# One float32r pass for the decay gates of a gated-linear-attention mixer: threefold gate rows and stacked gate weights

## The chip, the cores and the metric

The kernel runs on one core of a Trainium2 chip. The metric is the device time of one execution in microseconds (us); lower is better. PE is TensorE's matmul queue, PEld its weight loads, DVE is VectorE, ACT is ScalarE, POOL is GpSimd and SP is SyncE, which only issues transfers here.

## The reference, cut to what matters

One layer on a 1024 x 1024 input: a token mixer (gated linear attention beside a spatial-gating MLP), cross-attention into 256 memory tokens, and a SwiGLU FFN, each with RMSNorm before and after. The change touches only the decay gates of the linear attention, `loga` below: 1024 tokens, rank 16 in, 256 gates out, with a bias.

```python
def gla_mixer(q, k, v, g, a_lr, w_gate_up, b_gate, onorm):
    ...
    loga = jax.nn.log_sigmoid((a_lr @ w_gate_up + b_gate).astype(jnp.float32)) / GATE_TAU
    loga = loga.reshape(B, nc, CHUNK, GLA_HEADS, GLA_DK)
    cum = jnp.cumsum(loga, axis=2)
    cum_end = cum[:, :, -1:]
    k_dec = kc * jnp.exp(cum_end - cum)
    ...
```

## The kernel before, in words

The program is written out by hand, engine by engine, with semaphores; no scheduler reorders it. Almost every large product is split: an operand is rounded to float32r (`_hi`), the rounded value is subtracted from the original to give a float32r remainder (`_lo`), and TensorE runs three passes, hi by hi, lo by hi and hi by lo, into one PSUM bank (`three`, L2065 to L2067).

All engines walk the same list `STEPS`. The stages in order: the cross-attention's weights (xk, xq, xv, xo), the mixer's queries (4 steps `q`), its keys with the gate inputs (8 steps `k`, one for each block of 128 tokens), the mixer's other products (`vg`, then `su`, in blocks p1, p2, p6, p5, p3, p7, p4), then wo, s, o and the FFN. The k stage and the first vg steps, 122 to 160 us, are where the change sits.

**One k step t.** TensorE runs 24 passes of 272 columns (`linear`): 16 columns are the gate inputs, 256 are keys. ACT scales the 16 columns by the token's rstd into `a_rows` (L1143), whose column 64 holds ones, and the keys into `resid` (L1145). Then, lagging by steps, a block's gates are made:

1. PE turns `a_rows` (`turn_gate`, L2116), one step late.
2. DVE copies the turned 128 x 128 block from PSUM to `aT` (`gate_rows`, L1568).
3. PE multiplies `aT` by `wg` (`gate`, L2125), two steps late. Both are float32, and the hardware runs the product as two passes. `wg` holds the 16 weight rows and, in row 64, the bias.
4. DVE takes min(z, 0) (L1573) and 2 min(z, 0) - z (L1574); ACT takes Exp (L1117) and Ln (L1119); DVE subtracts (L1577) and announces `loga_ready`.

Steps 2 and 4 of neighbouring blocks stand in one fixed order on DVE, which in `evac` is:

```python
                elif kind == "k":
                    if t:
                        gate_rows(t - 1)
                    if t >= 2:
                        gate(t - 2)
```

So DVE's next `gate_rows` stands behind the L1577 of an older block, and that waits for ACT's Ln. ACT does a block's Exp and Ln in order with a split of streamed weights (`s_hi` L1265, `b_hi` L1249), whose remainders DVE makes (`s_lo` L1773, `b_lo` L1740). The last two gates, t = 6 and 7, stand in vg steps 0 and 1.

From the first vg steps on, PE also makes the suffix sums of `loga` (`suffix`, L2166, L2168), one block in each vg step. `suffix(t)` waits for `suf_read`, which ACT raises with its second Exp of the block before (L1225, behind L1223). Both stand behind ACT's Ln of a later gate: block 0's behind Ln of gate 5.

Before the k stage POOL clears `wg` (L874), loads weights and bias into it (L933) and then stores score weights (L926). `mix_neg` (L1966) is a small DVE operation in the first q step, behind a MEMSET of the lower half of the partitions (L1964). DVE combines streamed inputs by `s_make` (L1759, four operations).

Of the kernel before, what the change touches and what calls it, by code (L numbers as in the profile page):

```python
# [30 lines left out]
ALU = mybir.AluOpType  # L31
# [14 lines left out]
def build(nc, x, x_t, mem, mem_t, w_in, w_a, w_gate_up, b_gate, sg_ln_g, sg_ln_b,  # L46
# [224 lines left out]
    with ctx:  # L271
# [12 lines left out]
        def place(name, shape, dt, offset):  # L284
            return nc.alloc_sbuf_tensor_at(name, shape, dt, offset=offset)
# [48 lines left out]
        raw_a = place("raw_a", [P, KT, RANK], F32, at["half"])  # L334
        tok = place("tok", [P, 2, D], F32, at["tok"])
        state = place("state", [P, 2, 2, 2, P], F32, at["tok"])
        aT = place("aT", [P, T], F32, at["tok"] + 4 * K)
        gain = place("gain", [P, D], F32, at["gain"])
        gain_ln = place("gain_ln", [P, D], F32, at["tok"] + 4 * K)
        spare = place("spare", [P, CW], F32, at["spare"])  # L340
# [9 lines left out]
        later = little("later", [P, P])  # L350
        inchunk = little("inchunk", [P, 2])
        wg = little("wg", [P, KW])
        decay = little("decay", [P, TT, 4])
        mix_neg = little("mix_neg", [P, 4])

# [121 lines left out]
        def a_psum(t):  # L477
            return ps[:, (TR + 1, U)[t % 2], 0:P]
# [109 lines left out]
        def bank(n, w=CW):  # L588
            return ps[:, n % MM_BANKS, 0:w]
# [272 lines left out]
        def _(pool):  # L862
# [66 lines left out]
            rstd_of(("mem", 0))  # L929
            rstd_of(("mem", 1))  # L930

            for r, src in ((0, w_gate_up[0]), (CHUNK, b_gate[0:1, :])):
                pool.dma_start(wg[r:r + src.shape[0], :], src).then_inc(small_landed, 16)  # L933
            at_step = {SNO["xo" if n >= 16 else "xq", n % 16 // 8, n % 8]: n for n in range(32)}
            def rows(ap):
                return ap.rearrange("j p n -> p j n")
# [13 lines left out]
            for n in range(len(STEPS)):  # L950
                if n == X_SUMMED:
                    for no in range(9):
                        pool.wait_ge(stored[no], 16 * stage_uses(no, 32))
                    pool.memset(a_rows[:, :, :], 0.0).then_inc(consts, 1)
                    pool.wait_ge(consts, 5)
                    pool.memset(a_rows[:, :, CHUNK:CHUNK + 1], 1.0).then_inc(consts, 1)
                    pool.wait_ge(consts, 6)
                    block_sum(0, 0)
                    block_sum(0, 1)
                for t in X_SQUARE.get(n, ()):  # L960
                    rstd_of(("x", t))
                if n in at_step:
                    store(at_step[n])
# [77 lines left out]
        def _(act):  # L1041
# [79 lines left out]
            def evac(n):  # L1121
                kind, b, t = STEPS[n]
                if kind in ("xk", "xv"):
                    act.wait_ge(mm_done, n + 1)
                    f = 4 * b + t + (KT if kind == "xv" else 0)
                    nc.scalar.activation(kv_hi[:, f, :], bank(n, NM), ACT.Copy).then_inc(kv_hi_done, 1)
                elif kind == "xo":
                    act.wait_ge(mm_done, n + 1)
                    m = 16 + 8 * b + t
                    if stage_uses(stage_no(m), m):  # L1130
                        act.wait_ge(stored[stage_no(m)], 16 * stage_uses(stage_no(m), m))
                    if m == 16:
                        act.wait_ge(mm_done, SNO["xv", 1, 3] + 1)
                    nc.scalar.activation(stage_of(m), bank(n), ACT.Copy,
                                         scale=mem_rstd[:, t % MT:t % MT + 1]).then_inc(free_act, 1)
                elif kind == "k":
                    act.wait_ge(mm_done, n + 1)
                    if t == 0:
                        act.wait_ge(consts, 6)
                    act.wait_ge(rstd_ready, JNO["x", t] + 1)  # L1140
                    if t >= 2:
                        act.wait_ge(a_turned, t - 1)
                    nc.scalar.activation(a_rows[:, t % 2, 0:RANK], bank(n, RANK), ACT.Copy,  # L1143
                                         scale=x_rstd[:, t:t + 1]).then_inc(a_read, 1)
                    nc.scalar.activation(resid[:, t, CW:CW + KW], bank(n)[:, RANK:RANK + KW],  # L1145
                                         ACT.Copy, scale=x_rstd[:, t:t + 1]).then_inc(free_act, 1)
                    if t >= 2:
                        gate(t - 2)
                elif kind in ("vg", "su"):
                    block_evac(n, int(kind == "su"), BLOCKS[b], t)  # L1150
                elif kind in ("wo", "o"):
                    act.wait_ge(mm_done, n + 1)
                    if b == 0:
                        act.wait_ge(xx_act, 24)
                        m = y_first(kind, t)
                        nc.scalar.activation(JUNK, bank(n), ACT.Square, scale=D ** -0.5,
                                             accum_out=ssh[:, t:t + 1]).then_inc(y_squared, 1)
                        act.wait_ge(y_squared, m)
                    else:
                        square((kind + "_y", t), [bank(n)])  # L1160
                elif kind == "s":
                    act.wait_ge(top_ready, 8 * b + t + 1)
                    dst = half[:, t, :] if b == 0 else tok[:, t % 2, 0:CW]
                    if b == 1 and t >= 2:
                        act.wait_ge(tr_done, TRNO["probs", t - 2] + 1)
                    for h in range(2):
                        ins = nc.scalar.activation(dst[:, h * NM:(h + 1) * NM], bank(n)[:, h * NM:(h + 1) * NM],
                                                   ACT.Exp, bias=top[:, t % 2, h:h + 1], scale=XD ** -0.5,
                                                   accum_out=den[:, t % 2, h:h + 1])
                        if h:  # L1170
                            ins.then_inc(free_act, 1)
                        else:
                            ins.then_inc(exp_ready, 1)
# [299 lines left out]
        def _(dve):  # L1473
# [90 lines left out]
            def gate_rows(t):  # L1564
                dve.wait_ge(a_turned, t + 1)
                if t == 0:
                    dve.wait_ge(squared, squares(("x", 7)))
                nc.vector.tensor_copy(aT[:, t * P:(t + 1) * P], a_psum(t)).then_inc(a_ready, 1)  # L1568

            def gate(t):  # L1570
                dve.wait_ge(z_done, t + 1)
# [338 lines left out]
            for n in range(len(STEPS)):  # L1910
# [53 lines left out]
                    nc.vector.memset(wsT[CHUNK:P, :, 0:CHUNK], 0.0).then_inc(ws_ready, 1)  # L1964
                if STEPS[n] == ("q", 0, 0):
                    link(nc.vector.tensor_scalar(mix_neg[:, :], pre["mix"][:, 0:4], -1.0, None, ALU.mult))  # L1966
                if STEPS[n] == ("q", 0, 2):
                    dve.wait_ge(part_landed, 16)
                    dve.wait_ge(mm_done, SNO["q", 0, 1] + 1)
                    link(nc.vector.tensor_copy(wa_hi, raw_a[:, :, :]))  # L1970
                    nc.vector.tensor_tensor(wa_lo, raw_a[:, :, :], wa_hi.bitcast(F32),
                                            ALU.subtract).then_inc(wa_ready, 1)
# [88 lines left out]
        def _(pe):  # L2061
# [55 lines left out]

            def gate(t):
                if t == 0:
                    pe.wait_ge(small_landed, 16 * 2)  # L2120
                    pe.wait_ge(consts, 7)
                elif t >= 2:
                    pe.wait_ge(z_read, t - 1)
                pe.wait_ge(a_ready, t + 1)
                nc.tensor.matmul(z_psum(t), aT[:, t * P:(t + 1) * P], wg[:, :],  # L2125
                                 start=True, stop=True).then_inc(z_done, 1)

            pe.wait_ge(consts, 1)
# [135 lines left out]
            for n, (kind, b, t) in enumerate(STEPS):  # L2264
# [62 lines left out]
                elif kind == "q":  # L2327

                    pair, hf = 1 - t // 2, t % 2
                    if t == 0:  # L2330
                        pe.wait_ge(xt_lo, KT)
                    for k in range(KT):
                        if t == 0 and k % 2 == 0:
                            pe.wait_ge(lo_split, splits(4 * c + k // 2))
                        qs, ts = slice(pair * P, (pair + 1) * P), slice(hf * CW, (hf + 1) * CW)
                        ins = three(bank(n), (w_hi[:, s, k, qs], w_lo[:, s, k, qs]),
                                    (act_hi[:, k, ts], act_lo[:, k, ts]), k == 0, k == KT - 1)
                    ins.then_inc(mm_done, 1)
                elif kind == "k":
                    if t == 0:  # L2340
                        pe.wait_ge(wa_ready, 1)
                    linear(n, t, RANK + KW, KW - RANK)
                    if t:
                        turn_gate(t - 1)
                    if t >= 2:
                        gate(t - 2)
                else:
                    first = {"wo": "mix", "s": "xn2", "o": "probs"}.get(kind)
                    if first and b == 0:
                        pe.wait_ge(tr_lo, 2 * (TRNO[first, t] + 1))  # L2350
                    linear(n, t)
# [137 lines left out]
```

## Time and profile before

| | |
|---|---|
| median of 3 executions | 1251.92 us (1251.39 to 1252.01) |
| the profiled execution, its own time | 1251.65 us |
| span inside the profiled execution | 1249.9 us |
| PE busy | 1239.3 us, 99% of the span |
| DVE, ACT, POOL busy | 63%, 45%, 19% |
| time of PE's eight gate products in the chain of waits | 0.43 us each |

The span runs from the first to the last instruction; the execution's own time is 1.75 us more. A row's start counts from the span's start. Because matmul ends are modelled and passes overlap, what one pass costs PE is read from the distance of the starts, not from its duration.

### The profile page before, as it was taken

Reading aid. Unit: us, or ns where it says so; the run is one execution under the profiler, and the core shown is the slowest. Engines: PE = TensorE matmul, PEld = TensorE weight load, DVE = VectorE, ACT = ScalarE, POOL = GpSimd, SP = SyncE. Lnnn points to the kernel's source line nnn. Section 1 sums busy time; section 2 is a strip of 40 time slices with the busy share of each in tenths; the row PEclk is TensorE's granted clock in tenths of the full one; section 3 lists DMA queues with packets and bytes.
Section 4 is the critical chain, followed back from the end, with each engine's and each line's share of the span. In section 5 each row is a group of like instructions: output and inputs, shape, how many; then the busy total and the mean of one; then the engine's idle time right before and its main releaser. Section 6 shows DMA issues by size and latency. Waiting matters only on the chain.

```text
span 1249.9 us, 17399 instructions
## 1 busy us (share of the span) xinstructions
PE 1239.3 (99%) x6456; PEld 1037.9 (83%) x6456; DVE 792.1 (63%) x1144; ACT 566.9 (45%) x1021; POOL 240.3 (19%) x362
## 2 busy tenths in 40 slices
PE   9999999999999999999999999999999999999998
PEld 8998987878888888888878888888888888888886
DVE  6862666467864653546886666767866756565646
ACT  6575546564433532435554333333333334545432
POOL 1323122040110200021200000013554545000003
PEclk9999999999999999999999999999999999999999
DMA  9989677574410211121223545556654557897723
GB/s 383 389 271 378 171 224 206 163 185 152 169 67 36 85 51 51 52 84 68 73 103 119 204 180 188 209 189 224 235 173 152 176 201 248 288 339 232 239 86 135
DMA packets 76340, 224.33 MB, mean 179 GB/s; under 512 B 9040, under 2 KB 9184, under 8 KB 76256
## 3 DMA queue, kind: packets, MB, share of 16 engines
q1 hardware_dynamic: 59040, 163.95, 37.6%
q0 software_dynamic: 15776, 54.03, 13.3%
q10 hardware_dynamic: 1440, 5.24, 1.0%
q8 instruction: 51, 0.84, 0.3%
q14 instruction: 33, 0.27, 0.1%
HBM read 171.80 MB, written 68.16 MB: 192 GB/s over the span
## 4 chain that ended last, share of the span: by engine, by line
PE 91%; DMA 4%; issue 2%; DVE 2%; ACT 1%; POOL 1%; DVEq 0%; ACTq 0%; POOLq 0%
PE ps L2065 30%; PE ps L2066 29%; PE ps L2067 29%; DMA block_su_t<-in_w_in 2%; PE ps L2096 1%; DMA raw<-in_w_xkv 1%; DMA raw<-in_w_in 1%; PE ps L2218 1%; ACT ps L1062 0%; DVE w_lo L644 0%; DMA mem_first<-in_mem_t 0%; POOL rstd L915 0%; PE ps L2125 0%; PE ps L2166 0%; ACT w_hi L635 0%
## 5 line engine op out<-in xcount | busy, mean ns | idle before, releaser
L2065 PE MATMUL ps<-w_hi,act_hi 128*128 128x512 f32 (+1 forms) x448 | 171.0, 382 | 0.0
L2067 PE MATMUL ps<-w_hi,act_lo 128*128 128x512 f32 (+1 forms) x448 | 167.9, 375 | 0.0
L2066 PE MATMUL ps<-w_lo,act_hi 128*128 128x512 f32 (+1 forms) x448 | 167.8, 375 | 0.0
L2066 PE MATMUL ps<-act_lo,w_hi 128*128 128x512 f32 x384 | 149.4, 389 | 0.0
L1801 DVE TENSOR_TENSOR w_lo<-wraw,w_hi 128x512 fp32r<-128x512 f32 x126 | 95.9, 765 | 74.2 <-ACT w_hi L1281 74.1
L2065 PE MATMUL ps<-sums_hi,w_hi 128*128 128x512 f32 x352 | 137.2, 390 | 0.8 <-issue 0.8
L2067 PE MATMUL ps<-sums_hi,w_lo 128*128 128x512 f32 x352 | 137.0, 389 | 0.0
L1281 ACT ACTIVATE w_hi<-wraw 128x512 fp32r<-128x512 f32 x126 | 78.6, 628 | 90.5 <-PE ps L2067 71.0
L2065 PE MATMUL ps<-act_hi,w_hi 128*128 128x512 f32 x296 | 115.4, 390 | 0.1
L2067 PE MATMUL ps<-act_hi,w_lo 128*128 128x512 f32 x296 | 115.2, 389 | 0.0
L1807 DVE TENSOR_TENSOR w_lo<-wraw,w_hi 128x1024 fp32r<-128x1024 f32 x53 | 69.1, 1305 | 57.5 <-ACT w_hi L1292 57.2
L2065 PE MATMUL ps<-w_hi 128*128 128x512 f32 x264 | 102.7, 389 | 0.0
L2066 PE MATMUL ps<-w_lo,w_hi 128*128 128x512 f32 x264 | 102.7, 389 | 0.0
L2067 PE MATMUL ps<-w_hi,w_lo 128*128 128x512 f32 x264 | 102.7, 389 | 0.0
L2065 PEld LDWEIGHTS ps<-w_hi,act_hi 128*128 128x128 f32 x448 | 84.1, 188 | 15.4
L2067 PEld LDWEIGHTS ps<-w_hi,act_lo 128*128 128x128 f32 x448 | 84.1, 188 | 15.2
L2066 PEld LDWEIGHTS ps<-w_lo,act_hi 128*128 128x128 f32 x448 | 84.2, 188 | 14.5
L1292 ACT ACTIVATE w_hi<-wraw 128x1024 fp32r<-128x1024 f32 x53 | 56.2, 1061 | 71.1 <-PE ps L2067 57.8
L2066 PEld LDWEIGHTS ps<-act_lo,w_hi 128*128 128x128 f32 x384 | 72.1, 188 | 14.8
L2065 PEld LDWEIGHTS ps<-sums_hi,w_hi 128*128 128x128 f32 x352 | 66.1, 188 | 15.1 <-issue 1.2
L2067 PEld LDWEIGHTS ps<-sums_hi,w_lo 128*128 128x128 f32 x352 | 66.1, 188 | 13.9
L2066 PE MATMUL ps<-sums_lo,w_hi 128*128 128x512 f32 x176 | 68.5, 389 | 0.0
(313 smaller groups left out, 2622.6 us busy)
## 6 DMA issues: line engine op xcount, KB each, us to landing
wraw<-in_w_ffn_gu SPq DMA_DIRECT2D x42, 512.0 KB, 4.3
hidden_a<-ffn POOLq DMA_DIRECT2D x44, 256.0 KB, 3.4
hidden_s<-ffn POOLq DMA_DIRECT2D x44, 256.0 KB, 2.3
wraw<-hidden_s SPq DMA_DIRECT2D x35, 256.0 KB, 3.4
wraw<-down_sums SPq DMA_DIRECT2D x31, 256.0 KB, 4.5
wraw<-in_w_ffn_down SPq DMA_DIRECT2D x27, 256.0 KB, 4.4
b_raw<-in_w_in SPq DMA_DIRECT2D x12, 512.0 KB, 5.1
block_vg_t<-in_w_in POOLq DMA_DIRECT2D x6, 1024.0 KB, 9.0
```

The costliest lines, as they stand in the source:

```text
L1281: nc.scalar.activation(w_hi[:, 1, n % RING, :], b_of(kind, i), ACT.Copy).then_inc(ring_hi, 1)
L1292: nc.scalar.activation(pair_at(m, True), pairs[n % 4], ACT.Copy).then_inc(ring_hi, 2)
L1801: nc.vector.tensor_tensor(w_lo[:, 1, n % RING, :], b_of(kind, i), w_hi[:, 1, n % RING, :].bitcast(F32), ALU.subtract).then_inc(ring_lo, 1)
L1807: nc.vector.tensor_tensor(pair_at(m, False), pairs[n % 4], pair_at(m, True).bitcast(F32), ALU.subtract).then_inc(ring_lo, 2)
L2065: nc.tensor.matmul(out_, lh, rh, start=first, stop=False, skip_group_check=onto)
L2066: nc.tensor.matmul(out_, lh, rl, start=False, stop=False, skip_group_check=onto)
L2067: return nc.tensor.matmul(out_, ll, rh, start=False, stop=last, skip_group_check=onto)
L2096: ins = nc.tensor.transpose(ps[:, bank0 + b, j * CHUNK:(j + 1) * CHUNK], s[rows, :], ident[rows, rows])
L2218: ins = nc.tensor.matmul(sg_psum(t, h), wsT[:, h, :], half[:, t, h * P:(h + 1) * P], start=True, stop=True)
```

## The change

The gate product becomes one float32r pass. The three products of a split (hi by hi, lo by hi, hi by lo) are laid on three groups of the 128 contracted rows: rows 0 to 16 hold the rounded gate inputs and a one, rows 32 to 48 the remainder of the inputs (and 1 - 1 = 0), rows 64 to 80 the rounded inputs and a one again. The weight side holds rounded weights and bias in the first two groups and their remainder in the third.

For that, ACT writes the 16 columns three times into `a_rows` (48 elements for 16), POOL sets three columns to one, POOL loads weights and bias three times, DVE's copy of the turned block becomes a rounding CAST to float32r, and behind it a second DVE operation, on partitions 32 to 63 alone, overwrites the middle group with PSUM minus rounded. `link` makes this second operation wait for the first. Once, in the second q step, DVE rounds the stacked weights into `wg_parts` and makes the third group's remainder. PE's gate waits for `wg_parts` through the k stage's first wait.

```diff
-        aT = place("aT", [P, T], F32, at["tok"] + 4 * K)
+        aT = place("aT", [P, T], F32R, at["tok"] + 4 * K)
...
+        wg_parts = little("wg_parts", [P, KW], F32R)
...
-            for r, src in ((0, w_gate_up[0]), (CHUNK, b_gate[0:1, :])):
-                pool.dma_start(wg[r:r + src.shape[0], :], src).then_inc(small_landed, 16)
+            for r in (0, 32, 64):
+                pool.dma_start(wg[r:r + RANK, :], w_gate_up[0]).then_inc(small_landed, 16)
+                pool.dma_start(wg[r + RANK:r + RANK + 1, :], b_gate[0:1, :]).then_inc(small_landed, 16)
...
-                    nc.scalar.activation(a_rows[:, t % 2, 0:RANK], bank(n, RANK), ACT.Copy,
+                    thrice = a_rows[:, t % 2, 0:96].rearrange("p (j r) -> p j r", j=3)[:, :, 0:RANK]
+                    nc.scalar.activation(thrice, bank(n, RANK).unsqueeze(1).broadcast_to([P, 3, RANK]), ACT.Copy,
                                          scale=x_rstd[:, t:t + 1]).then_inc(a_read, 1)
...
-                nc.vector.tensor_copy(aT[:, t * P:(t + 1) * P], a_psum(t)).then_inc(a_ready, 1)
+                cols = slice(t * P, (t + 1) * P)
+                link(nc.vector.tensor_copy(aT[:, cols], a_psum(t)))
+                nc.vector.tensor_tensor(aT[32:64, cols], a_psum(t)[32:64, :], aT[32:64, cols].bitcast(F32),
+                                        ALU.subtract).then_inc(a_ready, 1)
...
+                if STEPS[n] == ("q", 0, 1):
+                    dve.wait_ge(small_landed, 16 * 6)
+                    link(nc.vector.tensor_copy(wg_parts[:, :], wg[:, :]))
+                    nc.vector.tensor_tensor(wg_parts[64:96, :], wg[64:96, :], wg_parts[64:96, :].bitcast(F32),
+                                            ALU.subtract).then_inc(wa_ready, 1)
...
-                    pe.wait_ge(small_landed, 16 * 2)
...
-                nc.tensor.matmul(z_psum(t), aT[:, t * P:(t + 1) * P], wg[:, :],
+                nc.tensor.matmul(z_psum(t), aT[:, t * P:(t + 1) * P], wg_parts[:, :],
                                  start=True, stop=True).then_inc(z_done, 1)
...
-                        pe.wait_ge(wa_ready, 1)
+                        pe.wait_ge(wa_ready, 2)
```

On DVE, in the k stage, the order before is this (`s_raw` and `s_lo` belong to the streamed inputs, `resid<-ps` and the two rows behind it to the older block's gate):

```order
L1568 COPY aT<-ps 128x128
L1759 SCALAR_TENSOR_TENSOR s_raw<-s_raw,mix_neg 128x512 x4
L1568 COPY aT<-ps 128x128
L1573 TENSOR_SCALAR resid<-ps 128x256
L1574 SCALAR_TENSOR_TENSOR resid<-resid,ps 128x256
L1577 TENSOR_TENSOR resid<-resid 128x256
L1773 TENSOR_TENSOR s_lo<-s_raw,s_hi 128x2048
```

and the same place now (its L1580, L1581 and L1584 are the L1573, L1574 and L1577 of before):

```order
L1573 CAST aT<-ps 128x128
L1574 TENSOR_TENSOR aT<-ps,aT 32x128
L1766 SCALAR_TENSOR_TENSOR s_raw<-s_raw,mix_neg 128x512 x4
L1573 CAST aT<-ps 128x128
L1574 TENSOR_TENSOR aT<-ps,aT 32x128
L1580 TENSOR_SCALAR resid<-ps 128x256
L1581 SCALAR_TENSOR_TENSOR resid<-resid,ps 128x256
L1584 TENSOR_TENSOR resid<-resid 128x256
L1780 TENSOR_TENSOR s_lo<-s_raw,s_hi 128x2048
```

Nothing has changed places: each of the eight copies now has a subtraction of 32 partitions behind it, and everything else on DVE stands behind that.

On POOL, between the rstd of the memory tokens and the first store of score weights, the change has six loads where two stood:

```order
L916 TENSOR_TENSOR mem_rstd<-var,mhalf 128x1
L934 DMA wg<-in_w_gate_up 16x256
L935 DMA wg<-in_b_gate 1x16x16
L934 DMA wg<-in_w_gate_up 16x256
L935 DMA wg<-in_b_gate 1x16x16
L934 DMA wg<-in_w_gate_up 16x256
L935 DMA wg<-in_b_gate 1x16x16
L927 DMA score_weights<-stage_a_97 128x512
```

The stores of the score weights stand behind four more loads.

## Rows read from the trace of the kernel before

**Rows 1.** The page's part 1: busy time, share and instructions of each engine.
```profile
PE 1239.3 (99%) x6456; PEld 1037.9 (83%) x6456; DVE 792.1 (63%) x1144; ACT 566.9 (45%) x1021; POOL 240.3 (19%) x362
```

**Rows 2.** Who PE waited for: us in total, times, longest (six rows in all).
```profile
PE ps L2131 <- POOL ident L877: 2.0, 1, 2.0
...
PE ps L2065 <- DVE b_lo L1740: 0.4, 1, 0.4
```

**Rows 3.** The chain of waits, first and last of eight gates: start, us, what.
```profile
131.88 0.43 PE ps L2125 x2
...
157.68 0.43 PE ps L2125 x2
```

**Rows 4.** Timeline of PE, xq products: start, us, line, operation (17 starts apart).
```profile
39.95 0.28 PE L2065 MATMUL ps<-kv_hi,w_hi 128*128 128x256 f32 x1
...
41.98 0.28 PE L2067 MATMUL ps<-kv_hi,w_lo 128*128 128x256 f32 x1
```

**Rows 5.** Timeline of DVE in the k stage; in brackets idle time and its releaser.
```profile
129.04 2.73 DVE L1759 SCALAR_TENSOR_TENSOR s_raw<-s_raw,mix_neg 128x512 f32<-128x512 f32 x4
131.91 0.29 DVE L1568 COPY aT<-ps 128x128 f32<-128x128 f32 x1
132.35 0.42 DVE L1573 TENSOR_SCALAR resid<-ps 128x256 f32<-128x256 f32 x1
132.81 0.42 DVE L1574 SCALAR_TENSOR_TENSOR resid<-resid,ps 128x256 f32<-128x256 f32 x1
...
136.02 2.29 DVE L1773 TENSOR_TENSOR s_lo<-s_raw,s_hi 128x2048 fp32r<-128x2048 f32 x1 [1.43 <-ACT s_hi L1265]
138.23 0.28 DVE L1568 COPY aT<-ps 128x128 f32<-128x128 f32 x1
138.43 0.42 DVE L1573 TENSOR_SCALAR resid<-ps 128x256 f32<-128x256 f32 x1
...
148.78 0.28 DVE L1568 COPY aT<-ps 128x128 f32<-128x128 f32 x1
...
151.77 0.42 DVE L1574 SCALAR_TENSOR_TENSOR resid<-resid,ps 128x256 f32<-128x256 f32 x1
...
153.80 0.28 DVE L1568 COPY aT<-ps 128x128 f32<-128x128 f32 x1
```

**Rows 6.** Timeline of ACT: Exp of gate 5, `decay` of block 0.
```profile
152.23 0.42 ACT L1117 ACTIVATE resid<-resid 128x256 f32<-128x256 f32 x1 [0.95 <-DVE resid L1574]
...
153.26 0.16 ACT L1225 ACTIVATE decay<-ps 128x4 f32<-128x4 f32 x1
```

**Rows 7.** Timeline, all engines: PE's weight loads of gate 5 and of suffix(1).
```profile
149.18 0.30 PEld L2125 LDWEIGHTS ps<-wg,aT 128*128 128x128 f32 x2
...
153.68 0.41 PEld L2166 LDWEIGHTS ps<-resid,later 128*128 128x128 f32 x2
```

**Rows 8.** Timeline of DVE, q stage: operations nearest to the added subtraction.
```profile
102.33 0.27 DVE L1964 MEMSET wsT<- 64x256 f32 x1
102.63 0.17 DVE L1966 TENSOR_SCALAR mix_neg<-mem_first 128x4 f32<-128x4 f32 x1
...
111.92 0.69 DVE L1599 TENSOR_SCALAR resid<-ps 128x512 f32<-128x512 f32 x1 [4.68 <-PE ps L2067]
...
112.78 0.29 DVE L1971 TENSOR_TENSOR w_lo<-raw_a,w_hi 128x128 fp32r<-128x128 f32 x1
```

**Rows 9.** Timeline, all engines: a DVE result that PE did wait for.
```profile
266.46 1.22 DVE L1740 TENSOR_TENSOR b_lo<-b_raw,b_hi 128x1024 fp32r<-128x1024 f32 x1
...
267.73 0.19 PEld L2065 LDWEIGHTS ps<-b_hi,s_hi 128*128 128x128 f32 x1 [0.84 <-DVE b_lo L1740]
```

**Rows 10.** Groups by line and shape, DVE: three-operand form on 128 columns.
```profile
L1791 DVE SCALAR_TENSOR_TENSOR state<-state,decay,ps 128x128 f32<-128x128 f32 x32 | 11.1, 347 | 8.3 <-PE ps L2188 5.8 <-ACT resid L1235 1.6
```

**Rows 11.** Timeline of POOL: the last load of the gate parameters, the next instruction.
```profile
26.06 0.50 POOL L933 DMA_DIRECT2D wg<-in_b_gate  x1
36.49 0.58 POOL L926 DMA_DIRECT2D score_weights<-stage_a  x1 [9.93 <-DVE stage_a L1593]
```

More of the change, by code:

```diff
@@ L955, in _ @@
                     pool.wait_ge(consts, 5)
-                    pool.memset(a_rows[:, :, CHUNK:CHUNK + 1], 1.0).then_inc(consts, 1)
+                    pool.memset(a_rows[:, :, 0:96].rearrange("p g (j r) -> p g j r", j=3)[:, :, :, RANK:RANK + 1],
+                                1.0).then_inc(consts, 1)
                     pool.wait_ge(consts, 6)
```

## The prediction

> **What bounds the kernel now.** I read the shares of busy time first: PE is busy 99% of the span [rows 1], so any pass taken from PE should shorten the program, as long as no other engine has to be waited for instead. The list of PE's waits comes next: six entries, 4.3 us together, and none is a gate, a turn or a suffix sum [rows 2]. So PE runs through the k stage without a stop. Third, the chain of waits prices a gate: its two float32 passes take 0.43 us, eight times [rows 3]. Last and most important, I follow DVE and ACT in time through the k stage [rows 5, 6]. The shares hide it, but from 132.35 to 153.42 us these two hand one another work with no gap: min and the second form on DVE, Exp and Ln on ACT, the subtraction on DVE, the next block's copy, and again, with two or three weight splits in between. PE isn't made to wait there, but its margins are small. The copy of block 5 ends at 148.78 + 0.28 = 149.06 us, and PE loads it at 149.18 [rows 5, 7]: 0.12 us to spare. ACT's `decay` for block 0 ends at 153.26 + 0.16 = 153.42 and PE loads the weights of suffix(1) at 153.68 [rows 6, 7]: 0.26 to spare.
>
> **What PE gains.** One float32r pass of 256 columns costs PE (41.98 - 39.95) / 17 = 0.12 us [rows 4]. A gate goes from 0.43 to 0.12: 0.31 less, eight times, 2.48 us in all. That is the whole possible gain, and it is the size of 0.2% of 1251.92 us, 2.5 us, which is about what a measurement of this kernel can tell from no change.
>
> **What DVE pays.** Call x the time by which one `gate_rows` grows on DVE. Today the instruction behind a copy starts 0.20 us after it, at 138.43 behind 138.23 [rows 5]. Now the subtraction waits for the copy's end. Behind such a linked first operation the second starts 0.04 after the end (132.35 + 0.42 against 132.81) [rows 5], so 0.28 + 0.04 = 0.32 after the copy's start. I expect no change of the copy's 0.28 from rounding. The subtraction itself is not in the trace; nearest is the 128-column subtraction in float32r, 0.29 us [rows 8], although on 128 partitions. How soon may the next instruction start? Ordinary neighbours overlap by 0.08: 136.02 + 2.29 against 138.23 [rows 5]. One neighbour does not: behind the MEMSET of the lower half of the partitions, the next operation, which waits for nothing of it, starts 0.03 after its end (102.33 + 0.27 against 102.63) [rows 8]. The subtraction also works on a part of the partitions that begins further down, and its successor begins at partition 0 again, so I take that row: 0.29 + 0.03 = 0.32. Then x = 0.32 + 0.32 - 0.20 = 0.44; with the overlap instead x = 0.32 + 0.21 - 0.20 = 0.33. I use 0.43, for rounding in the starts. Below, x cannot be under the 0.08 by which the subtraction must wait for the copy's end (0.28 against 0.20), with nothing for the subtraction itself; above, if the subtraction takes the 0.35 us of the three-operand form on 128 columns [rows 10] and the cast 0.35 too, x = 0.56.
>
> The Trainium skill, "VectorE: DVE Perf Modes", section "Two Vector instructions with no wait between them", has a rule for this: an instruction whose inputs or output begin in another quarter of the partitions than those of the instruction before is held until every earlier one has finished. It speaks against this change: by it the successor is held each time and x is 0.44; without it x is 0.33. The MEMSET row agrees with it; it is one row.
>
> **From x to the chain.** All times from rows 5 and 6. Seven copies lie on or ahead of the chain up to block 0's `decay`: blocks 0 to 6.
> - Block 0's copy delays `s_make`, which starts at 129.04. Its four operations would free DVE at 129.04 + 2.73 - 0.08 = 131.69; now at 131.69 + x = 132.12, so block 1's copy starts there and not at 131.91, where the turn released it.
> - Block 1's copy is followed by gate 0's min, at 132.12 + 0.20 + 0.43 = 132.75 against 132.35. Before, that min waited for the two-pass gate 0; this wait is gone, but DVE is late anyway. The chain enters 2x - 0.46 = 0.40 late.
> - Blocks 2 to 6 add x each. The second form of gate 5 (151.77), Exp, Ln and `decay` are late by 7x - 0.46 = 2.55 us.
>
> Nothing on the way absorbs it, for each link starts where the one before it ends.
>
> **Where PE then waits.** PE comes to gate 2 0.62 earlier than before and finds block 2 not ready; likewise at gates 4 and 5. Only the last wait counts, since PE idles until the same chain. At gate 5 the remainder ends at 148.78 + (5x - 0.46) + 0.32 + 0.29 = 151.08, PE follows 0.05 later (266.46 + 1.22 against 267.73 [rows 9]), and its load is 1.95 late. Gates 5 and 6 then give back 0.62. At suffix(1) `decay` ends at 153.42 + 2.55, PE loads at 156.02 against 153.68: 2.34 late, which is more than 1.95 - 0.62, so this wait binds. Gate 7 gives back 0.31 more and waits for nobody: block 7's copy, at 153.80 before [rows 5], is some 2.6 late and its remainder ends 0.61 later, at 157.0, while PE comes there at 157.68 + 2.34 = 160.0 [rows 3]. From there DVE is late by what PE is late. suffix(3) keeps its slack, because gate 7's z moves with PE.
>
> Sum: 7x - 0.46 - 0.26 + 0.05 - 0.31 = 7x - 0.98 = **+2.0 us**. Under x = 0.22 block 1's copy waits for its turn again, and the sum is 6x - 0.76: zero at x = 0.13, -0.3 us at the lower bound of 0.08, and even at x = 0 only -0.8. The gain of 2.48 is not to be had while this chain stands.
>
> **The rest, at nothing.** The two operations on `wg_parts` fall ahead of an evacuation of the q stage for which DVE waits 4.68 us [rows 8]; without that cover they cost some 0.9 us, twice the 0.42 of 256 columns [rows 5]. POOL's four further loads, 0.50 us of issue each, end before 29 us, and before 31 at twice that, while POOL next acts at 36.49 after 9.93 idle [rows 11]; a pair is 17 KB. ACT's 32 further elements stand ahead of an Exp for which ACT waits 0.95 us [rows 6]. Were the stretch from 160 us on to have a spot that doesn't move with PE, up to 0.4 us could come back: the wait for `b_lo` [rows 2].
>
> The profiled execution took 1251.65 us; with 2.0 that is 1253.65. The median of the runs stands 0.27 higher, so the forecast is 1251.92 + 2.0 = **1253.9 us**.
>
> **The rivals.**
> - *The successor overlaps* (x = 0.33): +1.3, 1253.2 us. For it: the ordinary DVE neighbours; against it: the MEMSET row. Chance 0.15.
> - *The remainder is dear* (slower): the subtraction reads PSUM and SBUF on a shifted quarter and takes more than I have from SBUF rows, at the same seven places. From x = 0.50 on, the loss passes 2.5 us; at x = 0.56 it is +2.9, 1254.8 us. For it: three-operand rows at 0.35; against it: those do one more step for each element. Chance 0.20.
> - *The whole gain arrives*: -2.48, 1249.4 us. It would need the chain to be looser than it reads, that is, `gate_rows` to wait now for something that the change removes. Only gate 0's z is such a wait. Chance 0.03.
> - *The product stays at two passes*: float32r operands, but no cheaper. Then gate 7 gives nothing back and the wait at suffix(1) is the same: 1254.3 us. Against it: rows 4. Chance 0.02.
> - The forecast (x about 0.43): 0.60.
>
> **Numbers.** The range takes the forecast, the overlap and most of the dear case, and 0.3 us for the spread of the runs: from 1252.2 (x near 0.2, where the sum is 0.4) to 1255.2. Slower by over 0.2% needs more than 1254.4: the dear case (0.20), a tenth of the forecast case (0.06) and half of the two-pass case (0.01), 0.27. Faster by over 0.2%: 0.03, the whole gain, which lies on that line. The rest, 0.70, is within.
>
> **What would show it.** Gate products as 8 passes, not 16, with starts 0.12 ahead of the next; DVE with 8 rows of 32 x 128 near 0.29, and the row behind each 0.32 after it; PE waits on `aT` at gates 2, 4 and 5, and on ACT's `decay` at suffix(1), 2.48 + 2.03 = 4.5 us together; gate 5's `min` 2.5 us later against the k stage's begin. Wrong if PE has no waits there (the chain was loose), or if those waits are there but the time is lost or won after 160 us.

## The result, and the profile after

| | before | the change |
|---|---|---|
| median | 1251.92 us (1251.03 to 1252.86, 15 runs) | 1254.59 us (1253.31 to 1255.38, 15 runs) |
| the profiled execution, its own time | 1251.65 us | 1254.01 us |
| span inside it | 1249.9 us | 1252.3 us |

The ratio of the times is 1.0022, with an interval of 1.0014 to 1.0029: 2.7 us slower, between 1.8 and 3.6. The forecast of 1253.9 us is 0.7 below the median and the range holds it. On which side of the 0.2% bound (2.5 us) the change stands is not settled: the interval lies on both sides. The ratios here and below leave out two disturbed executions, one of the kernel before (1887.56 us) and one of e3 (5122.42 us). The granted clock is 1.0 in both profiles.

The page's part 1 of the changed kernel, busy time, share and instructions of each engine:

```profile
PE 1237.8 (99%) x6448; PEld 1035.4 (83%) x6448; DVE 795.3 (64%) x1154; ACT 566.8 (45%) x1021; POOL 242.2 (19%) x366
```

PE has 8 instructions fewer and 1.5 us less busy time, DVE 10 instructions more [rows 1]. PE's busy time shows a gain; the loss is in the waits. All of PE's waits after (total, times, longest):

```profile
PE ps L2136 <- DVE aT L1574: 3.1, 3, 1.3
PE ps L2142 <- POOL ident L878: 2.0, 1, 2.0
PE ps L2077 <- issue: 0.8, 1, 0.8
PE ps L2177 <- DVE resid L1584: 0.7, 1, 0.7
PE ps L2077 <- DVE b_lo L1747: 0.6, 1, 0.6
PE ps L2077 <- DVE w_lo L645: 0.4, 1, 0.4
PE ps L2101 <- DVE tok L1497: 0.4, 1, 0.4
```

The first and the fourth are new [rows 2]: L2136 is the gate (before L2125), L1574 the added subtraction, L2177 the suffix sums (before L2166). Here they are in PE's timeline, with the two places at which the gain can be seen:

```profile
139.51 0.36 PE L2136 MATMUL ps<-wg_parts,aT 128*128 128x256 f32 x1 [1.25 <-DVE aT L1574]
...
146.84 0.36 PE L2136 MATMUL ps<-wg_parts,aT 128*128 128x256 f32 x1 [0.70 <-DVE aT L1574]
...
151.38 0.36 PE L2136 MATMUL ps<-wg_parts,aT 128*128 128x256 f32 x1 [1.10 <-DVE aT L1574]
...
156.31 0.45 PE L2177 MATMUL ps<-resid,later 128*128 128x256 f32 x1 [0.74 <-DVE resid L1584]
...
160.03 0.28 PE L2136 MATMUL ps<-wg_parts,aT 128*128 128x256 f32 x1
160.15 0.38 PE L2177 MATMUL ps<-resid,later 128*128 128x256 f32 x1
...
163.78 0.38 PE L2177 MATMUL ps<-resid,later 128*128 128x256 f32 x1
```

Gates 2, 4 and 5 and then suffix(1) wait. Gate 7, at 160.03, waits for nobody, and the next matmul starts 0.12 later where before it was 0.43 [rows 3]. The last row is suffix(3). Before, block 0's copy and suffix(3) stood here:

```profile
128.83 0.29 DVE L1568 COPY aT<-ps 128x128 f32<-128x128 f32 x1 [2.69 <-PE ps L2116]
...
161.57 0.38 PE L2166 MATMUL ps<-resid,later 128*128 128x256 f32 x1
```

With the change, DVE over the same time, the pieces that the working used:

```profile
128.83 0.29 DVE L1573 CAST aT<-ps 128x128 fp32r<-128x128 f32 x1 [2.69 <-PE ps L2128]
129.15 0.28 DVE L1574 TENSOR_TENSOR aT<-ps,aT 32x128 fp32r<-32x128 f32 x1
129.47 2.74 DVE L1766 SCALAR_TENSOR_TENSOR s_raw<-s_raw,mix_neg 128x512 f32<-128x512 f32 x4
132.24 0.29 DVE L1573 CAST aT<-ps 128x128 fp32r<-128x128 f32 x1
132.56 0.28 DVE L1574 TENSOR_TENSOR aT<-ps,aT 32x128 fp32r<-32x128 f32 x1
132.88 0.42 DVE L1580 TENSOR_SCALAR resid<-ps 128x256 f32<-128x256 f32 x1
...
138.77 0.28 DVE L1573 CAST aT<-ps 128x128 fp32r<-128x128 f32 x1
139.08 0.28 DVE L1574 TENSOR_TENSOR aT<-ps,aT 32x128 fp32r<-32x128 f32 x1
139.40 0.42 DVE L1580 TENSOR_SCALAR resid<-ps 128x256 f32<-128x256 f32 x1
...
154.51 0.42 DVE L1581 SCALAR_TENSOR_TENSOR resid<-resid,ps 128x256 f32<-128x256 f32 x1
...
156.54 0.28 DVE L1573 CAST aT<-ps 128x128 fp32r<-128x128 f32 x1
```

The copy of block 2 to gate 1's min takes 139.40 - 138.77 = 0.63 us, where it was 0.20 [rows 5]: x is 0.43. And ACT at the end of the chain:

```profile
154.96 0.42 ACT L1120 ACTIVATE resid<-resid 128x256 f32<-128x256 f32 x1 [1.37 <-DVE resid L1581]
...
156.00 0.17 ACT L1229 ACTIVATE decay<-ps 128x4 f32<-128x4 f32 x1
```

ACT's idle time ahead of that Exp grew from 0.95 us [rows 6] to 1.37: ACT waits for DVE longer, and PE for both.

**A measure for the experiments.** The start of block 0's copy lies between 128.41 and 129.23 us in the eight profiles read here, later waits (for `b_lo` near 267 us above all) come and go by up to 1.2, and the runs of one kernel spread by more than 0.6 to either side. So beside each time stands the *stretch*: from the start of block 0's copy (128.83 here) to the start of suffix(3), by which the gates are made. Before it is 161.57 - 128.83 = 32.74 us, with the change 163.78 - 128.83 = 34.95: +2.21 of the span's +2.4. The wait for `b_lo` grew by 0.2, from 0.4 [rows 2] to 0.6.

### The profile page after: what moved, and what is told of

It reads as the page before. It is cut to its first block, busy times and chain, and to the rows that moved or that the text cites. A ratio compares the mean times of both kernels' runs of the same rounds, so it can differ in the third digit from the quotient of the medians.

```text
span 1252.3 us, 17397 instructions
## 1 busy us (share of the span) xinstructions
PE 1237.8 (99%) x6448; PEld 1035.4 (83%) x6448; DVE 795.3 (64%) x1154; ACT 566.8 (45%) x1021; POOL 242.2 (19%) x366
## 4 chain that ended last, share of the span: by engine, by line
PE 90%; DMA 3%; DVE 3%; issue 2%; ACT 2%; POOL 0%; DVEq 0%; ACTq 0%; POOLq 0%
PE ps L2077 29%; PE ps L2078 29%; PE ps L2079 29%; DMA block_su_t<-in_w_in 2%; PE ps L2108 1%; DMA raw<-in_w_xkv 1%; PE ps L2229 1%; ACT ps L1065 0%; POOL rstd L916 0%; DMA mem_first<-in_mem_t 0%; DVE w_lo L645 0%; DVE b_lo L1747 0%; PE ps L2177 0%; DVE resid L1580 0%; ACT b_hi L1253 0%
```

## The experiments

**e1: no subtraction.** The change without the remainder: the cast alone stands on DVE, and PE's gain stays.

```diff
-                link(nc.vector.tensor_copy(aT[:, cols], a_psum(t)))
-                nc.vector.tensor_tensor(aT[32:64, cols], a_psum(t)[32:64, :], aT[32:64, cols].bitcast(F32),
-                                        ALU.subtract).then_inc(a_ready, 1)
+                nc.vector.tensor_copy(aT[:, cols], a_psum(t)).then_inc(a_ready, 1)
```

> The changed kernel without the subtraction behind the rounding copy: the middle group of the turned rows keeps the rounded inputs a second time, so the remainder of the gate inputs is left out (and the rounded product is counted twice). Everything else of the change stays: one float32r pass, three times as wide ACT rows, six POOL loads, the two operations on the stacked weights. Theory (the loss is what the subtraction adds to the DVE and ACT chain, x = 0.43 us each): x falls to 0, the chain enters 0.24 earlier than in the kernel before, ACT's decay for block 0 ends 0.24 earlier, and the time is 0.8 us under the kernel before (0.3 to 1.2), not the 2.5 that PE's passes alone would give, because PE still waits at suffix(1). Rival A (the loss comes from the rest of the change: wider rows, loads, weights): it stays 2 us above. Rival B (the chain doesn't bound at all without the subtraction): 2.5 us under.

Measured: 1251.55 us against 1251.57, ratio 1.0000 (0.9992 to 1.0009). The stretch is 161.17 - 129.23 = 31.94 us, 0.80 less than before, as worked out. PE's waits in it:

```profile
PE ps L2134 <- DVE aT L1573: 0.8, 2, 0.7
...
PE ps L2175 <- DVE resid L1582: 0.2, 1, 0.2
```

Without any cost on DVE, PE still waits for the same chain, and 0.80 of its 2.48 us arrives. The whole time shows none of it. Its interval, from 1.0 us under the kernel before to 1.1 over it, holds the 0.8 and holds zero, so the time settles neither; it does rule out rival A (2 us above) and rival B (2.5 us under). In the profiled execution the k stage begins 0.40 us later than before (129.23 against 128.83), and the span is 0.5 shorter. That the subtraction is what turns -0.80 into +2.21 follows from the stretch.

**e2: the cost alone.** The kernel before, with the linked subtraction on 32 partitions behind the copy, in float32; the gates stay two passes.

```diff
-                nc.vector.tensor_copy(aT[:, t * P:(t + 1) * P], a_psum(t)).then_inc(a_ready, 1)
+                cols = slice(t * P, (t + 1) * P)
+                link(nc.vector.tensor_copy(aT[:, cols], a_psum(t)))
+                nc.vector.tensor_tensor(aT[32:64, cols], a_psum(t)[32:64, :], aT[32:64, cols],
+                                        ALU.subtract).then_inc(a_ready, 1)
```

> The kernel before, its two-pass float32 gates untouched, with nothing added but the linked subtraction on partitions 32 to 63 behind each copy (rows that hold zeros). Theory: the same chain, the same x: decay for block 0 ends 2.75 us later than before, PE waits at suffix(1) and gets nothing back at gate 7, so 2.5 to 2.8 us slower than the kernel before, about as slow as the change. Rival A (the rest of the change costs the time): within 0.5 us of the kernel before. Waits of PE: fewer and shorter at the gates than in the change, since PE comes later to each, together as large as the loss.

Measured: 1253.86 us against 1251.57, ratio 1.0018 (1.0009 to 1.0028): 2.3 us by the medians, a little under the 2.5 to 2.8 that I took, which the interval (1.1 to 3.5) holds. The stretch is 164.19 - 128.97 = 35.22 us, +2.48. Counted from block 0's copy, PE is 0.77 us later than before at gate 2, 1.06 at gate 4, 2.09 at gate 5 and 2.41 at suffix(1), so it loses its time at the same four places. The cost alone does what cost and gain together do: 35.22 and 34.95 differ by 0.27, about the 0.31 of one gate, the one behind the last wait. The 2.48 us that PE saves are thus worth about that 0.27 as the program stands.

**e3 and e3b: the remainder in the first quarter.** The change with one thing moved: the subtraction works on partitions 0 to 31, where its neighbours begin, and no longer on 32 to 63. The sum that PE makes is the same, since the first two of the three weight parts are alike and the remainder may meet either. The same kernel ran twice, as e3 and e3b; the profile read here is that of e3b.

```diff
-                nc.vector.tensor_tensor(aT[32:64, cols], a_psum(t)[32:64, :], aT[32:64, cols].bitcast(F32),
+                nc.vector.tensor_tensor(aT[0:32, cols], a_psum(t)[0:32, :], aT[0:32, cols].bitcast(F32),
```

> The changed kernel with the remainder on partitions 0 to 31 and not on 32 to 63: the same sum, with the groups in another order, and the subtraction now begins at the same partition as its neighbours. Theory with the hold (an instruction that begins in another quarter than the one before waits for its end): the instruction behind the subtraction starts 0.2 us after the subtraction's start and not 0.32, x falls from 0.43 to 0.33, the copy of block 1 overlaps with the last of the four combining operations again, and the time falls by 0.7 to 0.9 us against the change, to 1.2 to 1.9 above the kernel before. Rival (no hold: the 0.32 is what any subtraction behind a linked copy costs): DVE starts as in the change, same time within 0.3 us.

> The change with the remainder on partitions 0 to 31, once more, for its profile. Theory with the hold: from a copy's start to the min behind the subtraction 0.53 us and not 0.63, block 1's copy again ahead of the end of the four combining operations, from block 0's copy to suffix(3) 34.95 - 0.8 = 34.1 to 34.2 us. Rival: 0.63 and 34.9 as in the change.

Measured: e3 1253.32 us against 1251.57, ratio 1.0013 (1.0004 to 1.0023); e3b 1253.08 against 1251.59, ratio 1.0015 (1.0005 to 1.0024). The stretch of e3b is 162.33 - 128.41 = 33.92 us, 1.03 less than with the change and 0.2 under the 34.1 to 34.2 that I took. DVE's timeline of e3b:

```profile
128.95 2.72 DVE L1766 SCALAR_TENSOR_TENSOR s_raw<-s_raw,mix_neg 128x512 f32<-128x512 f32 x4
131.59 0.27 DVE L1573 CAST aT<-ps 128x128 fp32r<-128x128 f32 x1
...
137.97 0.28 DVE L1573 CAST aT<-ps 128x128 fp32r<-128x128 f32 x1
138.28 0.28 DVE L1574 TENSOR_TENSOR aT<-ps,aT 32x128 fp32r<-32x128 f32 x1
138.49 0.40 DVE L1580 TENSOR_SCALAR resid<-ps 128x256 f32<-128x256 f32 x1
```

The operation behind the subtraction starts 0.21 us after it (138.49 against 138.28) where it was 0.32 (139.40 against 139.08), while the subtraction takes 0.28 in both. That is the overlap of 0.08 with its neighbour which the forecast gave up and the first rival kept. So the quarter in which the operation begins is what holds the next one, at 0.11 us each time.

**e4: the rows inside the gates.** The change with another order on DVE: each `gate_rows` moves from ahead of a gate into the pause in which DVE waits for ACT's Exp and Ln.

```diff
                                                op0=ALU.mult, op1=ALU.subtract).then_inc(z_read, 1)
+                if t not in (5, 7):
+                    gate_rows({0: 1, 6: 7}.get(t, t + 2))
                 dve.wait_ge(gate_l, t + 1)
                 nc.vector.tensor_tensor(za, zm, za, ALU.subtract).then_inc(loga_ready, 1)
+                if t == 0:
+                    gate_rows(2)
...
-                    if t:
-                        gate_rows(t - 1)
+                    if t == 1:
+                        gate_rows(0)
...
-                        if t == 0:
-                            gate_rows(TT - 1)
```

> The changed kernel with DVE's order alone altered: the copy and subtraction of a block are put into the time in which DVE waits for ACT's Exp and Ln of an older gate, between the second form and the last subtraction (block 1 in gate 0, block 2 behind gate 0, blocks 3 to 6 in gates 1 to 4, block 7 in gate 6). Theory (serial chain through DVE): the pair, 0.63 us, fits into that idle time of 0.93 us, so it leaves the chain; PE finds every block ready at the gates, and the next bound is ACT's decay for block 0 behind the Ln of gate 5, at about 152.3 us, where PE comes to suffix(1) at 151.5: 1.6 us faster than the kernel before (1.0 to 2.2). Rival (the added DVE time costs wherever it stands): as slow as the change, 2 to 2.7 above.

Measured: 1251.00 us against 1251.57, ratio 0.9995 (0.9986 to 1.0004). The stretch is 160.14 - 128.45 = 31.69 us, -1.05, less than the 1.6 that I took. The time, for which I had given 1.0 to 2.2 us, is 0.57 lower by the medians and misses that; its interval, 1.8 lower to 0.5 higher, doesn't settle it. No gate waits any more. In this stretch one wait is left, longer than with the change, and in the profiled execution `b_lo` takes 0.6 us more than before:

```profile
PE ps L2179 <- DVE resid L1586: 1.3, 1, 1.3
PE ps L2079 <- DVE b_lo L1749: 1.0, 1, 1.0
```

The first is at suffix(1). The name that it bears can't be right. It is the last announcement of `loga` by time, but suffix(1) needs that of block 1, long made. Right ahead of it ends ACT's `decay`, on which `suf_read` hangs:

```profile
152.38 0.17 ACT L1229 ACTIVATE decay<-ps 128x4 f32<-128x4 f32 x1
```

It ends at 152.38 + 0.17 = 152.55 us, and the matmul starts at 152.69. In ACT's order `decay` of block 0 stands behind Exp and Ln of gate 5, though nothing in it depends on gate 5.

**e5: and `decay` ahead of gate 5.** e4 with the remainder in the first quarter as in e3b, and on ACT block 0's second Exp and `decay` (`suffix(0)`) ahead of gate 5.

```diff
+                    if t == TT - 1:
+                        suffix(0)
                     if t >= 2:
...
-                if n in SUF_AT:
+                if SUF_AT.get(n):
                     suffix(SUF_AT[n])
...
```

> Three steps on top of the change: DVE's rows stand inside the waits for Exp and Ln as in the run before, the remainder lies on partitions 0 to 31, and ACT takes block 0's suffix sums and decay ahead of gate 5's Exp and Ln instead of behind them. Theory (PE's gain is there and only the chain withholds it): the wait at suffix(1), 1.26 us in the last run, goes too, PE runs through all eight gates and the suffix sums, and from block 0's copy to the start of suffix(3) PE takes 32.74 - 2.48 = 30.3 us, against 32.74 before and 34.95 in the change. The whole program gains 2.5 us on the kernel before, less what the wait for b_lo near 267 us takes back (0 to 0.6 more than before): 1.8 to 2.6 faster. Rival (another wait follows at once, on DVE's z or on ACT): the stretch stays over 31.2.

Measured: 1249.33 us against 1251.59, ratio 0.9984 (0.9975 to 0.9993), faster than both kernels; the 2.3 us between the medians lie within the 1.8 to 2.6 that I took. The stretch is 159.43 - 129.22 = 30.21 us, -2.53. PE has no wait left at a gate, a suffix sum or `b_lo`. On ACT, PE and DVE the old end of the chain now reads:

```profile
150.74 0.18 ACT L1231 ACTIVATE decay<-ps 128x4 f32<-128x4 f32 x1
```

```profile
152.03 0.59 PE L2181 MATMUL ps<-resid,later 128*128 128x256 f32 x2
```

```profile
152.21 0.43 DVE L1588 TENSOR_TENSOR resid<-resid 128x256 f32<-128x256 f32 x1 [0.93 <-ACT resid L1122]
```

PE begins suffix(1) 1.1 us after `decay` is there (150.92). The last row is gate 5's subtraction, the name under which e4's wait was listed: here it starts 0.18 us after suffix(1), which therefore doesn't need it. So the wait of e4 was for `decay`. What the quarter alone adds to e5 was not run apart. And this is what the pause in DVE's gate looks like when `gate_rows` fills it:

```profile
138.76 0.42 DVE L1583 SCALAR_TENSOR_TENSOR resid<-resid,ps 128x256 f32<-128x256 f32 x1
139.10 0.28 DVE L1575 CAST aT<-ps 128x128 fp32r<-128x128 f32 x1
139.41 0.28 DVE L1576 TENSOR_TENSOR aT<-ps,aT 32x128 fp32r<-32x128 f32 x1
140.11 0.42 DVE L1588 TENSOR_TENSOR resid<-resid 128x256 f32<-128x256 f32 x1 [0.42 <-ACT resid L1122]
```

Both operations are over at 139.69, and DVE still waits 0.42 us for ACT's Ln.

**e6: the same order without the change.** The kernel before with e5's order on DVE and ACT, its gates in float32 with two passes. Without it, one can't say whether e5 is fast by its order or by the change.

```diff
+                if t not in (5, 7):
+                    gate_rows({0: 1, 6: 7}.get(t, t + 2))
                 dve.wait_ge(gate_l, t + 1)
...
+                    if t == TT - 1:
+                        suffix(0)
...
```

> The kernel before with the same two changes of order, DVE's rows inside the gates and block 0's decay ahead of gate 5, its float32 two-pass gates untouched. Theory: PE waited for nothing there, so an order that frees DVE and ACT earlier gives nothing: the stretch from block 0's copy to suffix(3) stays at 32.7 and the time within 0.4 us of the kernel before. Its distance to the reordered change is PE's saving alone, 2.5 us. Rival (the order is worth something by itself): over 0.5 us faster.

Measured: 1251.00 us against 1251.59, ratio 0.9998 (0.9989 to 1.0006); stretch 161.26 - 128.52 = 32.74 us, the same as before to the hundredth. The medians differ by 0.59, but the interval runs from 1.4 lower to 0.8 higher, so the time settles neither the theory nor the rival. By the stretch the order alone wins nothing where PE didn't wait. From e6 to e5 the stretch falls by 2.53: that is the product's saving, 8 x 0.31 = 2.48, for the first time whole. The medians are only 1.67 apart, and the two spans 1.6: in the profile of e5 block 0's copy starts 0.70 us later than in that of e6 (129.22 against 128.52), for PE has waited 0.7 us for ACT's `stage` ahead of the k stage, which it does not in e6.

## Why the prediction was right, point by point

- **PE's gain**, right: 8 passes for 16 of them, and 0.31 us per gate, by gate 7's 0.12 and by e5 against e6. The two-pass rival is out.
- **x**, right: 0.43 measured, 0.43 taken. The subtraction takes 0.28 (0.29 from a row of 128 partitions), starts 0.31 or 0.32 behind the cast's start, and holds its successor; in e3b, where both begin in the same quarter, it does not. The Trainium skill, "VectorE: DVE Perf Modes", section "Two Vector instructions with no wait between them", says in a model of its own that an instruction is held until every earlier one has finished if an input of it begins in another quarter than the first input of the last instruction that read the same memory (SBUF or PSUM), or its output in another than the last output into that memory. The traces of the change and of e3b agree with it. The prediction's wording, which compares with the instruction in front alone, is narrower. The rival with overlap would have been right for a remainder on partitions 0 to 31: x is 0.32 there (138.49 - 137.97 - 0.20). The dear remainder is out.
- **The chain's entry**, mis-sized: 0.53 us late (132.88 against 132.35) where 2x - 0.46 = 0.40 was forecast. I let block 1's copy start 0.08 ahead of the end of `s_make`, as before; it started 0.03 behind (132.24 against 129.47 + 2.74 = 132.21). In e3b the overlap is there again (131.59 against 128.95 + 2.72 = 131.67). The forecast let the hold end with the instruction right behind the subtraction. It reaches further: `s_make` reads SBUF alone, and block 1's copy is the next to read PSUM, where the last to read had been the subtraction, on partition 32 (the last section shows it at more places). With 0.11 for this second hold the entry would have been 0.51.
- **The waits**, right in their places: gates 2, 4 and 5, then `decay` at suffix(1). `decay` ends at 156.17, 2.75 later than before, against 2.55 in the working: 0.13 more at the entry, the rest from 0.44 rather than 0.43 for each block. The waits' sum by the list is 3.1 + 0.7 = 3.8 us, not 4.5. What PE lost is nevertheless 2.48 + 2.21 = 4.69. The list counts idle time from the modelled end of the matmul ahead, and the next can start before that. In e5, where nothing waits here, a gate starts 0.03 us behind the start of the turn ahead of it, which lasts 0.27, and suffix(1) 0.20 behind gate 6, which lasts 0.36. So the list leaves out some 0.24 at each of the three gates and 0.16 at suffix(1), 0.88 together, and 3.8 + 0.88 is 4.68.
- **The sum**: +2.21 us in the stretch against +2.03. The mis-sized term is the entry. Another 0.2 in the span is the wait for `b_lo`, which the working only mentioned as a place where time might come back; it varies from profile to profile (none in e5, 1.2 in e3b), so this part is not shown to come from the change. The median's further 0.3 lies within the spread of the runs.
- **What I costed at nothing**, right: the parts of `wg` stand in the q stage, where DVE's wait for PE shrank from 4.68 us [rows 8] to 4.02, and ACT's wait ahead of the Exp, which covers the wider `a_rows`, grew from 0.95 us to 1.37. None of PE's waits names POOL's added loads or `wg_parts`.
- "The gain of 2.48 is not to be had while this chain stands": e1, e4 and e5 bear it out. Even free of charge the change gave 0.80; with the chain moved it gave 2.53.

## What to carry to other kernels

When PE is busy for 99% of the time and doesn't wait, a smaller product doesn't by itself win time. Read first, at each place where PE takes a result from a chain of other engines, how long ahead it was ready (here 0.12 and 0.26 us), for the gain ends there, and from there on PE pays for every operation added to the chain. Look in that chain for a pause in which the added work can lie, and for results that stand behind work that they don't depend on. Put an operation on a part of the partitions where its neighbours begin, if the layout allows it.

## What the runs showed of the hardware that I had not expected

- An operation that begins at partition 32 held more than its successor: it held the next reader of PSUM too, across operations on SBUF alone. In e4, with the remainder on partitions 32 to 63, `s_lo` stands between the subtraction and the next reader of PSUM, and elsewhere two operations that read only SBUF follow the subtraction:

```profile
135.05 0.28 DVE L1574 TENSOR_TENSOR aT<-ps,aT 32x128 fp32r<-32x128 f32 x1
135.53 2.29 DVE L1782 TENSOR_TENSOR s_lo<-s_raw,s_hi 128x2048 fp32r<-128x2048 f32 x1 [0.20 <-ACT s_hi L1269]
137.86 0.42 DVE L1580 TENSOR_SCALAR resid<-ps 128x256 f32<-128x256 f32 x1
...
154.03 0.28 DVE L1574 TENSOR_TENSOR aT<-ps,aT 32x128 fp32r<-32x128 f32 x1
154.73 0.43 DVE L1586 TENSOR_TENSOR resid<-resid 128x256 f32<-128x256 f32 x1 [0.42 <-ACT resid L1122]
155.07 0.42 DVE L1698 TENSOR_TENSOR resid<-resid 128x256 f32<-128x256 f32 x1
```

The reader of PSUM starts 0.04 us behind the end of `s_lo` (135.53 + 2.29 = 137.82), while the second SBUF operation starts 0.09 ahead of the end of the first (155.16). e5, with the remainder on partitions 0 to 31, has the same operations:

```profile
135.82 0.28 DVE L1576 TENSOR_TENSOR aT<-ps,aT 32x128 fp32r<-32x128 f32 x1
136.10 2.29 DVE L1784 TENSOR_TENSOR s_lo<-s_raw,s_hi 128x2048 fp32r<-128x2048 f32 x1
138.31 0.42 DVE L1582 TENSOR_SCALAR resid<-ps 128x256 f32<-128x256 f32 x1
```

There the reader starts 0.08 ahead of the end (138.39). Six such readers in e4 start 0.02 to 0.04 behind, the same six in e5 0.04 to 0.09 ahead. So what counts is the quarter of the last operation that read PSUM, and not only that of the neighbour.

- Stops of up to 1.25 us in the middle of the k stage left TensorE's granted clock at 1.0, the 2.4 GHz level.
- PE's list of waits understates a wait by what the matmul ahead still has to run by the model, 0.16 to 0.25 us each here, and names the announcement that came last, not the one that was needed: suffix(1) waited for ACT's `decay` under the name of DVE's subtraction.
